# Prompt attention in a two-layer decoder step: the sliding branch's values summed in the other 64 PSUM partitions, in turn with the selected branch's, and added by VectorE

## The chip, the cores and the metric

The kernel runs on one core of a Trainium2 chip. The metric is the device time of one execution in microseconds; the median of three runs stands for a kernel. One further execution was taken by the hardware profiler, and every row below comes from it. The engines are called by the profile's names: PE is TensorE's matmuls, PEld its weight loads, DVE is VectorE, ACT is ScalarE, POOL is GpSimd, SP is SyncE, which issues most of the DMAs.

## The reference

The reference is one inference step of a two-layer hybrid decoder for a prompt group (512 tokens, one sequence) and a sample group (8 sequences, one token each). The part that matters here is the prompt group's sparse attention: 8 query heads of 64 channels share 2 key/value groups, and three branches are gated and added.

```python
p_c = masked_softmax(logits_c, dist_c >= 0)
o_c = jnp.einsum('btghn,bngd->btghd', p_c, cv)          # compressed blocks
...
o_s = jnp.einsum('bghtks,bgtksd->btghd', p_sel, vg)     # selected blocks
...
o_w = jnp.einsum('bghtl,blgd->btghd', p_w, vwc)         # sliding window
...
o = g[:, :, 0] * o_c + g[:, :, 1] * o_s + g[:, :, 2] * o_w
```

With 512 prompt tokens there are 8 blocks of 64 and 16 may be selected, and the window is 512, so that for the prompt both the selected and the sliding branch see every earlier token. The two have keys and values of their own. All of it is float32.

## The kernel before

All engines run their own instruction streams, written out by hand and kept in order by semaphores. For each layer the prompt's attention is one stage of 32 steps (`NSTEP`): four heads per group (`i`), two groups (`g`), four tiles of 128 queries (`t` = 0 to 3), with `t` running fastest. Step n works on 128 queries against `t + 1` tiles of 128 keys. `s = n % 2` picks one of two buffers.

TensorE's order in step n is: `turn(n)` transposes the softmaxed probabilities of both branches into PSUM (L1105, L1106); `score(n + 1)` computes the next step's logits (L1092 selected, L1094 sliding, L1095 compressed); a quarter of a merge gate's projection (`gate`, L1133, 8 matmul records of 260 columns); `values(n)`; a second quarter of a gate. The gate work has nothing to do with attention; it is placed there to fill TensorE's time while the softmax is computed. In the last step of a layer no gate work is left.

The group `g` decides which 64 partitions hold a head: `r` is that half, and the sliding branch's queries and keys were copied into the other half (`crossed`), so that L1092 and L1094 contract over different 64 partitions.

`values(n)` (L1108 to L1122) sums all three branches' values in one region, `pa[0][r, 0:128]`: 64 partitions (channels) by 128 queries. It first runs over the key tiles of the selected branch, then over those of the sliding branch (L1119, contraction over 128 keys, 64 weight columns, 128 moving columns), and ends with the compressed branch (L1122, 7 to 31 rows). The profile shows each float32 matmul as two records, each with its own weight load.

VectorE's order in step n is: `copy(n)` (L1189, half of the transposed probabilities to SBUF; ScalarE's L1237 takes the other half and then L1238 the compressed one), `read(n + 1)` (L1166 to L1171: bias and row maximum), `gate_take(n)` (L1210), `normalise(n + 1)` (L1176 to L1184: divide and gate), `keep(n)` (L1194: the sum from PSUM to `oac`). ScalarE takes the exponentials between `read` and `normalise` (L1229, L1230). The waits that matter: `turn(n)` waits for `probs`, which L1184 raises; `score(n + 1)` and `values(n)` wait for `o_read` up to n, which `keep(n - 1)` raises; `values(n)` also waits for `lg_read` of the next step (L1171) and for the copies; `keep(n)` waits for `pv`, raised by the last compressed matmul. `link` in VectorE's stream makes the engine wait until the linked instruction has written its result.

SyncE stores each finished gate (L1074) and loads weights (L279); at the end of the stage it waits for all stores to land. The stage ends when every engine has finished, and only then does the next stage begin.

Of the kernel before, what the change touches and what calls it, by code (L numbers as in the profile page):

```python
# [12 lines left out]
ALU = mybir.AluOpType  # L13
# [3 lines left out]
P = 128  # L17
# [11 lines left out]
N_HEADS, N_KV, HD = 8, 2, 64  # L29
# [88 lines left out]
def build(nc, A, O):  # L118
# [5 lines left out]
    def sem(name):  # L124
        s = owner[-1].enter_context(nc.semaphore(name))
        sems.append(s)
        return s
# [19 lines left out]
    def sb(scope, name, shape, dt=F32):  # L147

        seen[name] = seen.get(name, 0) + 1
        if seen[name] > 1:  # L150
            name = f"{name}_{seen[name]}"
        return scope.enter_context(nc.sbuf_tensor(name, shape, dt))

    with stack:
# [27 lines left out]
        pa = [stack.enter_context(nc.psum_tensor(f"pa{i}", [P, 512], F32)) for i in range(2)]  # L182
# [117 lines left out]
        def whole(e, v):  # L300

            e.wait_ge(raw_full[v % RING], landed(v))
# [475 lines left out]
        for L in range(DEPTH):  # L778
          with phase_semaphores():
# [5 lines left out]
            z, oac, u_c, us_c, w1, w2, b2row, cbias, gateT, k_new, nat_new, q_blk = (S[n] for n in (  # L785
                "z", "oac", "u_c", "us_c", "w1", "w2", "b2row", "cbias", "gateT", "k_new", "nat_new", "q_blk"))
            Z_K, Z_A, Z_C = 4, 10, 16
            upto_b2 = S["b2"]
            nat = sb(upto_b2, f"nat{L}", [P, 5, KV_W])
# [149 lines left out]
            with phase_semaphores(), ExitStack() as outer:  # L939
              with ExitStack() as scope:  # L940
                ck = sb(outer, "ck", [P, NCH])
                cv = sb(outer, "cv", [NCH, P])
# [78 lines left out]
              with ExitStack() as scope:  # L1021
# [10 lines left out]
                pT = sb(scope, "pT", [P, 2, 2, SEQ])  # L1032
                pTc = sb(scope, "pTc", [NCH, 2, P])
                toep_l = [sem("toep_l0"), sem("toep_l1")]
                logit, lg_read, expd, ptr, ptr_used, pv, o_read = (sem(n) for n in (
                    "logit", "lg_read", "expd", "ptr", "ptr_used", "pv", "o_read"))
# [7 lines left out]
                def step(n):  # L1044

                    i, k = divmod(n, STEPS)
                    g, t = divmod(k, QT)
                    return i, g, t, n % 2, slice(g * HD, (g + 1) * HD), (t + 1) * P, 7 + 8 * t

                def quanta(n):  # L1050

                    return range(min(EACH * (n + 1), 4 * NG), min(EACH * (n + 2), 4 * NG))
# [10 lines left out]
                with nc.Block() as block:  # L1063
# [19 lines left out]
                    @block.tensor  # L1083
                    def _(e):
                        def score(n):
                            i, g, t, s, r, w, nc_ = step(n)
                            if n:
                                e.wait_ge(lg_read, n)
                                if n >= 2:
                                    e.wait_ge(o_read, n - 1)  # L1090
                            q = z[r, i, t * P:(t + 1) * P]
                            e.matmul(pg[:, 0, 0, 0:w], q, z[r, Z_K + 2, 0:w], start=True, stop=True)  # L1092
                            x = slice((1 - g) * HD, (2 - g) * HD)
                            e.matmul(pg[:, 0, 1, 0:w], crossed[x, i, t * P:(t + 1) * P], crossed[x, HPG, 0:w], start=True, stop=True)  # L1094
                            e.matmul(pa[0][:, 2 * P:2 * P + nc_], q, ck[r, 0:nc_], start=True, stop=True).then_inc(logit, 1)  # L1095

                        def turn(n):
                            i, g, t, s, r, w, nc_ = step(n)
                            e.wait_ge(probs, n + 1)
                            if n:  # L1100
                                e.wait_ge(ptr_used, 2 * n)
                                e.wait_ge(ptc_used, n)
                            for b in range(2):
                                for kt in range(t + 1):
                                    e.transpose(pn[:, b, kt * P:(kt + 1) * P], s_lg[:, s, b, kt * P:(kt + 1) * P], ident[:])  # L1105
                            e.transpose(pa[1][0:nc_, 0:P], s_cm[:, s, 0:nc_], ident[:]).then_inc(ptr, 1)  # L1106

                        def values(n):  # L1108
                            i, g, t, s, r, w, nc_ = step(n)
                            if n + 1 < NSTEP:  # L1110
                                e.wait_ge(lg_read, n + 2)
                            e.wait_ge(ptr_used, 2 * n + 2)
                            if n:
                                e.wait_ge(o_read, n)
                            out = pa[0][r, 0:P]
                            for b in range(2):
                                for kt in range(t + 1):
                                    col = 128 * (3 if b == 0 else 5) + g * HD
                                    e.matmul(out, nat[:, kt, col:col + HD], pT[:, s, b, kt * P:(kt + 1) * P],  # L1119
                                             start=b == 0 and kt == 0, stop=False)  # L1120
                            e.wait_ge(ptc_used, n + 1)
                            e.matmul(out, cv[0:nc_, r], pTc[0:nc_, s, :], start=False, stop=True).then_inc(pv, 1)  # L1122

                        def gate(j):
                            u, part = divmod(j, 4)
                            h, late = divmod(part, 2)
                            v = vg + u
                            if part == 0:
                                whole(e, v)
                            if late == 0 and u:  # L1130
                                e.wait_ge(gate_read, 2 * u + h - 1)
                            for k in range(4 * late, 4 * late + 4):
                                mm = e.matmul(pg[:, 1, h, 0:HALF], w_raw[:, v % RING, k * P:(k + 1) * P], act_f[:, k, h * HALF:(h + 1) * HALF],  # L1133
                                              start=k == 0, stop=k == KC - 1)
                            if part == 1:
                                mm.then_inc(gate_half, 1)
                            if part == 3:
                                mm.then_inc(unit_done, 1)

                        e.wait_ge(ck_ready, 1)  # L1140
                        e.wait_ge(cv_ready, 1)
                        score(0)
                        for j in range(EACH):
                            gate(j)
                        for n in range(NSTEP):
                            turn(n)
                            if n + 1 < NSTEP:
                                score(n + 1)
                            for at_, j in enumerate(quanta(n)):
                                if at_ == 1:  # L1150
                                    values(n)
                                gate(j)
                            if len(quanta(n)) < 2:
                                values(n)

                    @block.vector
                    def _(e):
                        link = lambda x: dve_chain(e, x)
# [32 lines left out]
                        def keep(n):  # L1191
                            i, g, t, s, r, w, nc_ = step(n)
                            e.wait_ge(pv, n + 1)
                            e.tensor_copy(oac[r, i, t * P:(t + 1) * P], pa[0][r, 0:P]).then_inc(o_read, 1)  # L1194

                        def gate_take(n):

# [16 lines left out]
                        for n in range(NSTEP):  # L1214
                            copy(n)
                            if n + 1 < NSTEP:
                                read(n + 1)
                            gate_take(n)
                            if n + 1 < NSTEP:
                                normalise(n + 1)  # L1220
                            keep(n)
# [35 lines left out]
            with phase_semaphores(), ExitStack() as scope:  # L1257
# [13 lines left out]
                cv = sb(scope, "cvs", [P, NB, 2, P])  # L1271
# [938 lines left out]
            with ExitStack() as scope:  # L2210
                v0 = L * U_END
                c0 = L * CONV_END
                sq, t, ms, r = S["norm_c"]
# [186 lines left out]
```

## Time and profile before

| | us |
|---|---|
| median of 3 runs (lowest to highest) | 3238.15 (3236.55 to 3245.14) |
| the profiled execution's own time | 3238.64 |
| its span | 3236.9 |
| TensorE matmul busy in the span | 2912.6 |
| VectorE busy in the span | 1514.7 |
| one cycle of four steps (t = 0 to 3), of which there are 8 in a layer | 28.05 |

The span is the time from the first to the last instruction; 1.7 us of the execution lie around it. A matmul's record is longer than the time for which it holds the engine, because matmuls are pipelined: the distance from start to start is what counts. Idle time of VectorE and ScalarE costs nothing as long as TensorE is the one that is always late.

### The profile page before, as it was taken

The numbers are of one execution on the slowest core, as the hardware profiler recorded it, in microseconds if no ns is written. First come the engines' busy times: TensorE is split into PE (matmuls) and PEld (weight loads), VectorE is DVE, ScalarE is ACT, GpSimd is POOL, SyncE is SP. The second block draws the span as 40 slices with busy tenths as digits, with TensorE's granted clock in tenths as the row PEclk, the third lists the DMA queues.
The fourth block names the chain that finished last, engine by engine and source line by source line (L and its number), as shares of the span: only waits on it lengthen the run. The fifth ranks groups of instructions, "written<-read, shape, count | busy, mean of one in ns | idle before, by whom it ended". The sixth has DMA issues, their size and how long they took to land. (4 is left out here: it accounts for less than half of the span.)

```text
span 3236.9 us, 49048 instructions
## 1 busy us (share of the span) xinstructions
PE 2912.6 (90%) x18896; PEld 2600.6 (80%) x18896; DVE 1514.7 (47%) x3248; ACT 887.0 (27%) x1967; POOL 163.4 (5%) x118
## 2 busy tenths in 40 slices
PE   5989979989799788999989899799988978799997
PEld 3977767876698688999979677687767968799997
DVE  4345547767353325553243455576663331455523
ACT  1133326520122122222221333355001320322221
POOL 1000000000002012000020000000000110300001
PEclk8979999988699667999989799899888985799998
DMA  5331226533244011333332322455232340133331
GB/s 164 100 112 56 69 84 188 174 105 89 68 123 169 27 46 53 92 92 92 93 82 75 108 69 58 146 172 181 63 88 89 109 156 0 53 92 92 90 90 56
DMA packets 486397, 312.81 MB, mean 97 GB/s; under 512 B 111703, under 2 KB 464285, under 8 KB 485637
## 3 DMA queue, kind: packets, MB, share of 16 engines
q1 hardware_dynamic: 451604, 301.79, 31.3%
q10 hardware_dynamic: 34560, 7.88, 1.1%
q8 instruction: 151, 2.47, 0.3%
q14 instruction: 82, 0.66, 0.1%
HBM read 290.37 MB, written 28.07 MB: 98 GB/s over the span
## 5 line engine op out<-in xcount | busy, mean ns | idle before, releaser
L336 PE MATMUL pg<-act_hi,w_lo 128*128 128x260 f32 x2304 | 482.8, 292 | 71.5 <-DVE act_lo L427 46.1
L336 PE MATMUL pg<-act_lo,w_hi 128*128 128x260 f32 x2304 | 476.3, 289 | 0.0
L336 PE MATMUL pg<-act_hi,w_hi 128*128 128x260 f32 x2304 | 475.5, 289 | 0.0
L298 DVE TENSOR_TENSOR w_lo<-w_raw,w_hi 128x1024 fp32r<-128x1024 f32 x216 | 266.0, 1232 | 399.5 <-ACT w_hi L290 399.5
L336 PEld LDWEIGHTS pg<-act_hi,w_lo 128*128 128x128 f32 x2304 | 366.3, 195 | 80.6 <-DVE w_lo L298 36.5
L336 PEld LDWEIGHTS pg<-act_lo,w_hi 128*128 128x128 f32 x2304 | 367.6, 195 | 0.0
L336 PEld LDWEIGHTS pg<-act_hi,w_hi 128*128 128x128 f32 x2304 | 367.4, 195 | 0.0
L290 ACT CAST w_hi<-w_raw 128x1024 fp32r<-128x1024 f32 x216 | 225.9, 1046 | 416.1 <-PE pg L336 339.7
L1362 DVE COPY pair<-pg 64x256 f32<-64x256 f32 x512 | 218.5, 427 | 113.3 <-PE pg L1458 62.1
L1458 PE MATMUL pg<-pair,w 128*128 128x256 f32 x1024 | 264.4, 381 | 0.0
L1133 PE MATMUL pg<-act_f,w_raw 128*128 128x260 f32 x1024 | 263.3, 401 | 0.0
L1362 ACT COPY pair<-pg 64x256 f32<-64x256 f32 x512 | 186.8, 365 | 174.6 <-PE pg L1440 100.1
L1133 PEld LDWEIGHTS pg<-act_f,w_raw 128*128 128x128 f32 x1024 | 187.8, 193 | 36.6 <-issue 10.6
L1440 PE MATMUL pg<-ident,ring 128*128 128x128 f32 x1024 | 158.9, 280 | 37.3 <-DMA ring<-in_cache_kv 24.5
L1440 PEld LDWEIGHTS pg<-ident,ring 128*128 128x128 f32 x1024 | 121.9, 143 | 80.4 <-ACT pair L1362 31.7
L1458 PEld LDWEIGHTS pg<-pair,w 128*128 128x128 f32 x1024 | 175.4, 191 | 13.3
L1490 PE MATMUL pg<-act_f,w_raw 128*128 128x260 f32 x512 | 140.7, 437 | 3.3 <-DVE room L1816 2.6
L336 PE MATMUL pg<-hid_hi,w_lo 128*128 128x260 f32 x704 | 141.9, 283 | 0.0
L336 PE MATMUL pg<-hid_hi,w_hi 128*128 128x260 f32 x704 | 141.5, 282 | 0.0
L336 PE MATMUL pg<-hid_lo,w_hi 128*128 128x260 f32 x704 | 141.3, 282 | 0.0
L1490 PEld LDWEIGHTS pg<-act_f,w_raw 128*128 128x128 f32 x512 | 109.7, 219 | 31.1 <-issue 9.8
L373 POOL TENSOR_TENSOR sq_hi<-sq_hi 128x520 f32<-128x520 f32 x48 | 69.9, 1456 | 1117.7 <-ACT sq_hi L365 1116.1
(418 smaller groups left out, 4303.8 us busy)
## 6 DMA issues: line engine op xcount, KB each, us to landing
ring<-in_cache_kv SPq DMA_DIRECT2D x512, 128.0 KB, 2.3
w_raw<-in_w_ffn_in SPq DMA_DIRECT2D x88, 512.0 KB, 3.8
w_raw<-in_w_in SPq DMA_DIRECT2D x80, 512.0 KB, 4.0
cmem<-in_cache_mem SPq DMA_DIRECT2D x16, 1024.0 KB, 12.0
w_raw<-in_w_ffn_out SPq DMA_DIRECT2D x32, 512.0 KB, 3.6
gate_scratch<-z SPq DMA_DIRECT2D x32, 260.0 KB, 2.3
G<-gate_scratch SPq DMA_DIRECT2D x32, 260.0 KB, 5.3
win<-in_cache_win SPq DMA_DIRECT2D x16, 512.0 KB, 5.0
```

What stands on the lines that cost most here:

```text
L290: (e.copy(dst, src) if e is nc.scalar else e.tensor_copy(dst, src)).then_inc(whi_ready, 1)
L298: e.tensor_tensor(w_lo[:, n % 2, :], w_raw[:, v % RING, :], w_hi[:, n % 2, :].bitcast(F32), ALU.subtract).then_inc(w_ready, 1)
L336: mm = e.matmul(pg[:, ts, h, 0:wd], w[:, wk], x[:, k0 + k, at:at + wd], start=first and k == 0 and n == 0, stop=last and k == kn - 1 and n ...
L373: e.tensor_tensor(self.acc, self.acc, self.square_of(c), ALU.add).then_inc(sq_used, 2 if c == 1 else 1)
L1133: mm = e.matmul(pg[:, 1, h, 0:HALF], w_raw[:, v % RING, k * P:(k + 1) * P], act_f[:, k, h * HALF:(h + 1) * HALF], start=k == 0, stop=k == ...
L1362: mm = copy(pair[q * HD:(q + 1) * HD, j % 2, :, g, 32 * r:32 * r + 32], src[:, q])
L1440: mm = e.transpose(pg[:, 0, m % 2, x * P:(x + 1) * P], ring[:, n % 2, 4 * r + x, kv * P:(kv + 1) * P], ident[:])
L1458: mm = e.matmul(pg[:, 1, n % 2, kv * 256:(kv + 1) * 256], w1[:, kv, 2 * r + i, :], pair[:, m // 4 % 2, 2 * r + i, :, :].rearrange("p g n - ...
L1490: mm = e.matmul(pg[:, 1, h, 0:HALF], w_raw[:, v % RING, k * P:(k + 1) * P], act_f[:, k, h * HALF:(h + 1) * HALF], start=k == 0, stop=k == ...
```

## The change

In `values(n)` the sliding branch's matmuls write to the other 64 partitions of the same PSUM bank, `pa[0][x, 0:128]` with `x` the half that `r` is not, and the two branches take turns, key tile by key tile: selected, sliding, selected, sliding. The number of matmuls, their sizes and their operands stay the same. The compressed branch is added to the selected one's half as before. `keep(n)` then copies the selected half to `oac` and waits for that copy with `link`, and a new VectorE instruction adds the sliding half, from the other 64 partitions of PSUM, to `oac`; it now raises `o_read`.

```diff
--- before.py
+++ after.py
@@ -1112,14 +1112,15 @@
                             e.wait_ge(ptr_used, 2 * n + 2)
                             if n:
                                 e.wait_ge(o_read, n)
+                            x = slice((1 - g) * HD, (2 - g) * HD)
                             out = pa[0][r, 0:P]
-                            for b in range(2):
-                                for kt in range(t + 1):
+                            for kt in range(t + 1):
+                                for b in range(2):
                                     col = 128 * (3 if b == 0 else 5) + g * HD
-                                    e.matmul(out, nat[:, kt, col:col + HD], pT[:, s, b, kt * P:(kt + 1) * P],
-                                             start=b == 0 and kt == 0, stop=False)
+                                    e.matmul(out if b == 0 else pa[0][x, 0:P], nat[:, kt, col:col + HD], pT[:, s, b, kt * P:(kt + 1) * P],
+                                             start=kt == 0, stop=b == 1 and kt == t, skip_group_check=True)
                             e.wait_ge(ptc_used, n + 1)
-                            e.matmul(out, cv[0:nc_, r], pTc[0:nc_, s, :], start=False, stop=True).then_inc(pv, 1)
+                            e.matmul(out, cv[0:nc_, r], pTc[0:nc_, s, :], start=False, stop=True, skip_group_check=True).then_inc(pv, 1)
 
                         def gate(j):
                             u, part = divmod(j, 4)
@@ -1191,7 +1192,10 @@
                         def keep(n):
                             i, g, t, s, r, w, nc_ = step(n)
                             e.wait_ge(pv, n + 1)
-                            e.tensor_copy(oac[r, i, t * P:(t + 1) * P], pa[0][r, 0:P]).then_inc(o_read, 1)
+                            x = slice((1 - g) * HD, (2 - g) * HD)
+                            at_q = slice(t * P, (t + 1) * P)
+                            link(e.tensor_copy(oac[r, i, at_q], pa[0][r, 0:P]))
+                            e.tensor_tensor(oac[r, i, at_q], pa[0][x, 0:P], oac[r, i, at_q], ALU.add).then_inc(o_read, 1)
 
                         def gate_take(n):
```

## Rows read from the trace of the kernel before

**Rows 1.** The page's part 1: busy us (share), instructions.

```profile
PE 2912.6 (90%) x18896; PEld 2600.6 (80%) x18896; DVE 1514.7 (47%) x3248; ACT 887.0 (27%) x1967; POOL 163.4 (5%) x118
```

**Rows 2.** Windows view, one cycle of four steps; columns in the first row.

```profile
core 0: us, PE busy (x) PEld busy (x) DVE busy (x) ACT busy (x) POOL busy (x), PEclk, DMA share, GB/s
300.91:328.96 28.05, 28.05 (x161) 21.75 (x160) 14.11 (x64) 9.49 (x36) 0.00 (x0) 1.00 0.23 67
```

**Rows 3.** One line's instructions, L1119: ns min/median/max, first and last start us.

```profile
L1119 PE MATMUL pa<-pT,nat x640: 272/273/324, 248.1 to 2049.4; 128*64 128x128 f32 x160
```

**Rows 4.** Timeline, TensorE: start us, us, engine, line, what; (xN) records merged.

```profile
304.25 0.65 PE L1119 MATMUL pa<-pT,nat 128*64 128x128 f32 x4
310.61 1.09 PE L1119 MATMUL pa<-pT,nat 128*64 128x128 f32 x8
...
314.70 0.69 PE L1092 MATMUL pg<-z 64*128 64x512 f32 x1
314.71 0.69 PE L1094 MATMUL pg<-crossed 64*128 64x512 f32 x1
315.23 0.59 PE L1092 MATMUL pg<-z 64*128 64x512 f32 x1
315.66 0.30 PE L1095 MATMUL pa<-ck,z 64*128 64x31 f32 x2
...
317.84 1.52 PE L1119 MATMUL pa<-pT,nat 128*64 128x128 f32 x12
319.30 0.43 PE L1122 MATMUL pa<-pTc,cv 23*64 23x128 f32 x2
...
325.08 1.96 PE L1119 MATMUL pa<-pT,nat 128*64 128x128 f32 x16
```

**Rows 5.** Timeline, VectorE and weight loads: end of `normalise`, start of `turn`.

```profile
305.95 0.35 DVE L1184 TENSOR_SCALAR s_lg<-s_lg,coef 128x256 f32<-128x256 f32 x1
306.83 0.47 PEld L1105 LDWEIGHTS pn<-ident,s_lg 128*128 128x128 f32 x3
...
312.88 0.41 DVE L1184 TENSOR_SCALAR s_lg<-s_lg,coef 128x384 f32<-128x384 f32 x1
313.62 0.69 PEld L1105 LDWEIGHTS pn<-ident,s_lg 128*128 128x128 f32 x5
...
320.68 0.48 DVE L1184 TENSOR_SCALAR s_lg<-s_lg,coef 128x512 f32<-128x512 f32 x1
321.29 1.02 PEld L1105 LDWEIGHTS pn<-ident,s_lg 128*128 128x128 f32 x8
321.51 1.04 PE L1105 MATMUL pn<-ident,s_lg 128*128 128x128 f32 x8
...
326.27 0.28 DVE L1184 TENSOR_SCALAR s_lg<-s_lg,coef 128x128 f32<-128x128 f32 x1
...
328.96 0.36 PEld L1105 LDWEIGHTS pn<-ident,s_lg 128*128 128x128 f32 x2
```

**Rows 6.** Timeline, the stage's last step, layer 0.

```profile
462.97 0.69 DVE L1189 COPY pT<-pn 128x512 f32<-128x512 f32 x1 [1.21 <-PE pa L1106]
463.72 1.72 PEld L1119 LDWEIGHTS pa<-pT,nat 128*64 128x64 f32 x16 [1.05 <-DVE pT L1189]
464.48 0.32 SPq L1074 DMA_DIRECT2D gate_scratch<-z  x1
...
466.07 0.29 DVE L1194 COPY oac<-pa 64x128 f32<-64x128 f32 x1 [2.08 <-PE pa L1122]
```

**Rows 7.** One line's instructions, L1074: its DMAs.

```profile
DMA to landing us min/median/max: 2.1/2.3/2.4
```

**Rows 8.** Timeline, weight loads of the sample group's value matmuls.

```profile
775.50 0.77 PEld L1616 LDWEIGHTS pa<-psT,sel 128*64 128x64 f32 x12
```

**Rows 9.** Groups of VectorE by form, layer 0's stage: busy us, mean ns.

```profile
L1210 DVE TENSOR_TENSOR z<-pg,factor 128x260 f32<-128x260 f32 x32 | 13.6, 424 | 0.0
L1194 DVE COPY oac<-pa 64x128 f32<-64x128 f32 x32 | 9.1, 286 | 8.6 <-PE pa L1122 8.3
```

## The prediction

> **What bounds the kernel now.** I read the page's engine table first: TensorE's matmuls are busy for 90% of the span, VectorE for 47% [rows 1]. Then the windows view of the stage that the change touches, cut to one cycle of four steps: TensorE is busy for all of its 28.05 us, VectorE for half, and the granted clock is 1.00, the 2.4 GHz level [rows 2]. So a microsecond taken from TensorE here can be a microsecond of the program, as long as something else isn't late at once. The stage occurs in both layers, and the value matmuls are 640 records in all [rows 3], 40 in each of 16 cycles.
>
> Next the timeline of TensorE, for what a value matmul costs. The runs of 4, 8, 12 and 16 records last 0.65, 1.09, 1.52 and 1.96 us [rows 4]: each four more cost 0.44, so 0.109 us a record from start to start. This is streaming time of 128 columns, and the weight load of the next record is hidden in it. The block of a cycle is 40 × 0.109 = 4.4 us, 70 us over the program.
>
> Last, the question that decides how much of a saving counts: how late is `turn` of the next step after the probabilities that it needs? From the end of L1184 to the first weight load of L1105 it is 306.83 − 306.30 = 0.53 us for t = 1, 313.62 − 313.29 = 0.33 for t = 2, 321.29 − 321.16 = 0.13 for t = 3 and 328.96 − 326.55 = 2.41 for t = 0 [rows 5]. TensorE is the bound, but in three steps of four the softmax chain is only a little behind it.
>
> **What the change removes: streaming time.** The selected and the sliding matmul of a key tile now use different halves of the array's columns. If both halves stream at once, two records cost what one does. No row shows two column halves at work together, so I bound it. The nearest rows are those of `score`: the selected and sliding logits use different halves of the array's rows, and both start within 0.01 us (314.70, 314.71); the second pass of the two, 512 columns each, takes 315.66 − 315.23 = 0.43 us [rows 4], which is 4 × 0.109: the time of one. So the engine does run two tiles side by side in float32, and a pair of value records would cost 0.109 instead of 0.218. The weight loads could be the next limit: where matmuls are too short to matter, twelve loads of 128x64 follow each other in (0.77 − 0.14)/11 = 0.057 us [rows 8] (0.14 is one record's length), 0.115 for the two of a pair. A pair then saves 0.103 to 0.109 us, less up to 0.05 once a step for the first load of the second half (the two L1122 records start 0.43 − 0.27 = 0.16 apart, 0.05 over 0.11, for a first load of 64 columns [rows 4]). Steps have 2, 4, 6 and 8 pairs: 0.16 to 0.22, 0.36 to 0.44, 0.57 to 0.65 and 0.77 to 0.87 us.
>
> The other bound is no overlap (nothing saved), and a switch of halves that costs something (the second rival). I take the full overlap, since the rows nearest to it show exactly that for row halves.
>
> The Trainium skill gives a price between: "TensorE: Matmul & The Clock Gate", section "Measured speedup vs the span model", has 2.38 times for three column tiles. As an estimate from that page a pair would run 2.38/3 × 2 = 1.59 times faster, 0.137 us; no run here shows it, and by it the sum below would be some 20 us instead of 24.
>
> **What of it counts.** When TensorE comes to `turn` earlier it meets the softmax chain. The chain itself keeps its length: logits, L1166, exponentials, L1184 all hang on `turn` and `score`, not on `values`. How far can `turn` move? In the last step, where TensorE really waits, it starts 463.72 − 463.66 = 0.06 us after VectorE's copy [rows 6]. A weight load of 128 columns ahead of the first stream costs 0.10 (the first pass of `score` takes 0.53, the second 0.43 [rows 4]), so the first matmul of `turn` can run 0.16 after L1184. Now it starts 0.22 after its weight load (321.51 against 321.29 [rows 5]), thus 0.75, 0.55, 0.35 and 2.63 us after L1184 for t = 1, 2, 3 and 0. The room is 0.59, 0.39, 0.19 and 2.47. The values of t = 0 are ahead of the turn of t = 1, and so on:
>
> - t = 0: saves 0.16 to 0.22, room 0.59; I take 0.20.
> - t = 1: saves 0.36 to 0.44, room 0.39; 0.38.
> - t = 2: saves 0.57 to 0.65, room 0.19; 0.19. Here two thirds are lost, and the softmax of t = 3 is late next.
> - t = 3: saves 0.77 to 0.87, room 2.47; 0.83.
>
> A cycle gets 1.60 us shorter, 26.45 instead of 28.05. Over 16 cycles that is 25.6 us. The last step of each layer has no `turn` behind it: there the stage ends with SyncE's wait for the last store, issued at 464.48 and landing 2.1 to 2.4 us later [rows 6, 7], about 466.7, after `keep` ends at 466.36; the store hangs on a gate, not on the values. So I take off 2 × 0.83 and keep 23.9 us, with ends of 16 × 1.48 − 1.5 = 22.1 and 16 × 1.67 − 1.7 = 25.0.
>
> **What it adds: VectorE's work.** Each of 64 steps gets an addition of 64x128, one operand in PSUM. Its nearest rows are the copy of the same shape, 0.286 us, and the two-operand L1210 with 260 columns, 0.424 [rows 9]; I take 0.29, and with the wait that `link` adds (0.06 at most, as between engines [rows 6]) `keep` takes 0.6 to 0.75 instead of 0.29. That is 64 × 0.35 = 22 us of VectorE's time, which I cost at nothing for these reasons. `keep` comes after `normalise`, so the next `turn` is already released. Behind it on VectorE stand `copy` and `read`, and both wait for TensorE: `copy` for the end of `turn`, `read` for `score`. On TensorE the wait for `o_read` stands before `score`, behind `turn`. The shortest `turn` that the chain would hold up is that of t = 1: four transposes and the compressed one, 5 × 0.11 with 0.27 until the last has drained, 0.7 us and more after it begins, itself 0.16 after L1184; `keep` is done by 0.75. In t = 0 `turn` is shorter, but still 1.5 us away. If that cover failed, it would cost up to 0.35 in the steps bound by the chain. In the last step `keep` would end at 466.36 − 0.8 + 0.35, still ahead of the store. The new wait holds nothing but `copy` behind it.
>
> **The rivals.**
>
> *The halves don't overlap.* Both tiles need all 128 rows of the array, which the two halves of `score` do not; the streams may then go one after the other, 0.109 each as now. Nothing is saved, VectorE's addition stays hidden: 3238.6 to 3239 us. For it: no row shows two column halves at once. Against: two row halves do run at once.
>
> *Each switch of halves costs, and it gets slower.* Where TensorE changes from 128x64 value matmuls to the 23-row compressed one, the next record starts 319.30 − 319.09 = 0.21 after the last instead of 0.11, and its first stream is 0.05 late on top [rows 4] (319.09 is the end of the twelve less 0.27): 0.15 for a switch. If going from one column half to the other is such a switch, then 2(t + 1) − 1 of them fall in a step, 16 in a cycle, 256 in all: 38 us, nearly all on the path since TensorE is full, so 3277 us. It decides as soon as start to start goes over 0.109. Against it: from L1092 to L1094, also other tiles of the same size, it takes 0.01 [rows 4].
>
> A weaker form loses only the hidden weight load, 0.05 a record, 640 × 0.05 = 32 us, 3271 us. A rule of the Trainium skill points to this one: in "TensorE: Matmul & The Clock Gate", section "The mechanism" (of packing), weight loads overlap running matmuls only where the row groups differ, and here they never differ. The trace does not agree for one column half: 0.109 a record is too short for a load of 0.05 and a stream of 0.107 (0.43 × 128/512) in turn. The page "TensorEngine Tiling (Array Packing)", section "Key Properties", says that only a change of mode drains, which fits the 0.01.
>
> *The longer `keep` lands in the chain* in three steps of four: 48 × 0.35 = 17 us back, 3232 us.
>
> **How the numbers follow.** From the profiled execution's own 3238.64 us the forecast is 3214.7 us, 0.5 us above the median of the runs if read against that, which is less than their spread. Chances: the forecast, with an overlap of whatever degree above a half, 0.70; no overlap 0.19; a cost per switch, in both forms, 0.08; `keep` in the chain 0.03. The forecast's own range: half an overlap, 0.055 a pair, gives 0.11 + 0.22 + 0.19 + 0.44 a cycle, 16 × 0.96 − 0.9 = 14.5 us or 3224; if the chain gave way too, the full 0.22 + 0.44 + 0.65 + 0.87 would be 16 × 2.18 − 1.7 = 33 us or 3205.5, which I think unlikely; so 3209 to 3224. To leave out no more than two in ten the range must reach the case without overlap: 3209 to 3239.5. A difference under 0.3% (10 us) is about what a measurement of this kernel can't tell from none. Faster than that 0.70 (the forecast), the same 0.22 (no overlap, and `keep` in the chain), slower 0.08.
>
> **What would show it.** In the profile after: value records in pairs that start together, 16 records in about 1.1 us instead of 1.96; TensorE no longer full, waiting for L1184's line before `turn` in t = 2 and t = 3 and not before t = 0 or 1; a cycle of about 26.5 us; an addition of about 0.3 us, with `copy` still released by TensorE. The prediction is wrong if the records still start 0.109 or more apart, or if `turn` is found waiting before t = 1 as well.

## The result, and the profile after

| | median, us | runs | before, us | ratio, 95% interval |
|---|---|---|---|---|
| changed kernel | 3209.73 (3206.40 to 3210.61) | 3 | 3238.15 | 0.9904, 0.9879 to 0.9929 |
| changed kernel, measured again | 3215.13 (3212.94 to 3221.92) | 5 | 3238.84, 17 runs | 0.9927, 0.9914 to 0.9940 |

The change makes the kernel faster: the medians differ by 28 us in the first measurement (31 by its ratio, which is not that of the two medians) and by 24 us in the second. 3214.7 us was forecast. The profiles tell more precisely than the totals what the change itself is worth, so the engine table and one cycle of the stage come first (columns as in [rows 1, 2]):

```profile
PE 2874.8 (90%) x18896; PEld 2557.6 (80%) x18896; DVE 1534.1 (48%) x3312; ACT 887.9 (28%) x1967; POOL 163.5 (5%) x118
300.44:326.75 26.31, 26.11 (x161) 19.44 (x160) 15.29 (x68) 9.51 (x36) 0.00 (x0) 1.00 0.26 72
```

TensorE's busy time fell by 38 us [rows 1], and a cycle takes 26.31 us instead of 28.05 [rows 2]. TensorE is no longer busy for all of it: 0.20 us are idle, at the same granted clock of 1.00. VectorE has 15.29 us of work in a cycle, 1.2 more. The value matmuls, in the timeline of TensorE:

```profile
303.78 0.44 PE L1120 MATMUL pa<-pT,nat 128*64 128x128 f32 x4
309.93 0.66 PE L1120 MATMUL pa<-pT,nat 128*64 128x128 f32 x8
316.73 0.88 PE L1120 MATMUL pa<-pT,nat 128*64 128x128 f32 x12
323.73 1.09 PE L1120 MATMUL pa<-pT,nat 128*64 128x128 f32 x16
```

These are the blocks of 4, 8, 12 and 16 records that lasted 0.65, 1.09, 1.52 and 1.96 us [rows 4]. Each four more now cost 0.22 us: 0.109 us for a pair, where a single record had cost 0.109. The two column halves run side by side, and no loss is to be seen.

What came of it, step by step, is read from the start of the compressed branch's transpose (L1106), the last of each `turn`, in five steps in a row (t = 0, 1, 2, 3, 0); the kernel before, then the changed one:

```profile
301.35 0.27 PE L1106 MATMUL pa<-ident,s_cm 128*7 128x128 f32 x1
307.48 0.27 PE L1106 MATMUL pa<-ident,s_cm 128*15 128x128 f32 x1
314.50 0.27 PE L1106 MATMUL pa<-ident,s_cm 128*23 128x128 f32 x1
322.38 0.27 PE L1106 MATMUL pa<-ident,s_cm 128*31 128x128 f32 x1
329.40 0.27 PE L1106 MATMUL pa<-ident,s_cm 128*7 128x128 f32 x1
```

```profile
300.88 0.27 PE L1106 MATMUL pa<-ident,s_cm 128*7 128x128 f32 x1
306.80 0.27 PE L1106 MATMUL pa<-ident,s_cm 128*15 128x128 f32 x1
313.38 0.27 PE L1106 MATMUL pa<-ident,s_cm 128*23 128x128 f32 x1
321.04 0.27 PE L1106 MATMUL pa<-ident,s_cm 128*31 128x128 f32 x1
327.19 0.27 PE L1106 MATMUL pa<-ident,s_cm 128*7 128x128 f32 x1
```

The distances were 6.13, 7.02, 7.88 and 7.02; they are 5.92, 6.58, 7.66 and 6.15. The savings are 0.21, 0.44, 0.22 and 0.87 us, where the value blocks got 0.21, 0.43, 0.64 and 0.87 shorter. So three steps got all that TensorE saved, and that of t = 2 a third. Why, the waits of layer 0's stage (us in total, times, longest) and the turn of t = 3 tell:

```profile
PEld pn L1105 <- DVE s_lg L1185: 6.3, 16, 0.6
PE pn L1105 <- DVE s_lg L1185: 1.6, 8, 0.2
```

```profile
319.57 0.48 DVE L1185 TENSOR_SCALAR s_lg<-s_lg,coef 128x512 f32<-128x512 f32 x1
319.97 0.27 DVE L1197 COPY oac<-pa 64x128 f32<-64x128 f32 x1
320.11 0.86 PEld L1105 LDWEIGHTS pn<-ident,s_lg 128*128 128x128 f32 x8 [0.60 <-DVE s_lg L1185]
320.11 1.09 PE L1105 MATMUL pn<-ident,s_lg 128*128 128x128 f32 x8 [0.20 <-DVE s_lg L1185]
320.28 0.29 DVE L1198 TENSOR_TENSOR oac<-pa,oac 64x128 f32<-64x128 f32 x1
...
321.24 0.18 PEld L1092 LDWEIGHTS pg<-z 64*128 64x128 f32 x1 [0.20 <-issue]
```

In 16 of the layer's 32 steps (t = 2 and t = 3) the first weight load of `turn` now waits for the end of `normalise` (L1185), which it never did before. Only in the eight of t = 3 do the transposes themselves wait: in the turn of t = 2 the first one still starts 1.86 us after the gate block ahead of it (310.87 to 312.73), as before (311.98 to 313.84). In the turn of t = 3 L1185 ends at 320.05 and the weight load starts 0.06 later; in the kernel before TensorE came 0.13 after it by itself [rows 5]. The rows of L1197 and L1198 are the new work: the copy and the addition end at 320.57, well ahead of the scores at 321.24 that wait for them.

### The profile page after: what moved, and what is told of

It reads as the page before. It is cut to its first block and busy times, and to the rows that moved or that the text cites. A ratio compares the mean times of both kernels' runs of the same rounds, so it can differ in the third digit from the quotient of the medians.

```text
span 3204.6 us, 49112 instructions
## 1 busy us (share of the span) xinstructions
PE 2874.8 (90%) x18896; PEld 2557.6 (80%) x18896; DVE 1534.1 (48%) x3312; ACT 887.9 (28%) x1967; POOL 163.5 (5%) x118
## 3 DMA queue, kind: packets, MB, share of 16 engines
q10 hardware_dynamic: 34560, 7.88, 1.1%
```

## The experiments

The theory was: the overlap of the column halves gives all of the gain; it is cut where the softmax chain of the next step is late; VectorE's addition costs nothing. The rivals are named with each run. For each run one row is shown of how far the first and the last L1106 of layer 0 lie apart (the two last figures ahead of the semicolon, in us). For the two kernels known so far:

```profile
L1106 PE MATMUL pa<-ident,s_cm x32: 272/273/273, 245.2 to 462.7; 128*7 128x128 f32 x8, 128*15 128x128 f32 x8, 128*23 128x128 f32 x8, 128*31 128x128 f32 x8
```

```profile
L1106 PE MATMUL pa<-ident,s_cm x32: 272/273/273, 248.3 to 452.6; 128*7 128x128 f32 x8, 128*15 128x128 f32 x8, 128*23 128x128 f32 x8, 128*31 128x128 f32 x8
```

That is 217.5 and 204.3 us for 31 steps, 13.2 less; layer 1 gains as much, so the stages give 26 us of the 32 by which the two profiled spans differ.

### The size of the gain

The edit: none, the changed kernel again.

> The changed kernel once more, to size the gain. In the two profiles at hand the attention stage accounts for 2 x 13.07 = 26.1 us of the 32.2 us by which the spans differ; the rest lies before, between and after the stages, where no instruction was changed. Theory: only the 26 us are the change's own, and the rest is the difference between one execution and another in work that is the same, so the ratio comes out near 1 - 26/3238 = 0.992. Rival: the shorter stage also speeds up what follows it, and the ratio stays near 0.9900 (32 us).

The ratio is 0.9927 (0.9914 to 0.9940), 24 us, and the stage is the same to the tenth, 204.4 us:

```profile
L1106 PE MATMUL pa<-ident,s_cm x32: 272/273/273, 246.8 to 451.2; 128*7 128x128 f32 x8, 128*15 128x128 f32 x8, 128*23 128x128 f32 x8, 128*31 128x128 f32 x8
```

The profiled execution of this run was the slowest of its five, 3221.92 us; that of the changed kernel before it was the fastest of its three, 3206.40. Spans and mean granted clocks of the two:

```profile
core 0: 3204.6 us, clock 0.895
```

```profile
core 0: 3220.1 us, clock 0.890
```

The program is the same and so is its stage; 15.5 us of difference lie outside it, with a mean granted clock of 0.895 against 0.890. So single executions wander by several us in the work that the change does not touch. Where, the rows of layer 1 tell (the kernel before, the changed one, the changed one again):

```profile
L1106 PE MATMUL pa<-ident,s_cm x32: 272/273/273, 1829.2 to 2046.7; 128*7 128x128 f32 x8, 128*15 128x128 f32 x8, 128*23 128x128 f32 x8, 128*31 128x128 f32 x8
L1106 PE MATMUL pa<-ident,s_cm x32: 272/273/273, 1807.3 to 2011.6; 128*7 128x128 f32 x8, 128*15 128x128 f32 x8, 128*23 128x128 f32 x8, 128*31 128x128 f32 x8
L1106 PE MATMUL pa<-ident,s_cm x32: 272/273/273, 1819.5 to 2023.8; 128*7 128x128 f32 x8, 128*15 128x128 f32 x8, 128*23 128x128 f32 x8, 128*31 128x128 f32 x8
```

From the last L1106 of layer 0 to the first of layer 1 it is 1366.5 us before, and 1354.7 and 1368.3 in two executions of the changed kernel: this stretch added 12 us to the first difference between spans, and nothing to the second. The theory holds: the two stages give 26 us, and no lasting gain appears behind them. Rather the contrary: from the last L1106 of layer 1 to the end it is 1190.1 to 1190.2 us in the three profiles with one half (the kernel before, and two runs below) and 1192.8 to 1196.3 in all six with two halves. So 3 to 6 of the 26 us seem to be lost there again; that rests on one execution of each, and why is not shown.

### Where the overlap comes from

First the order alone, in the kernel before:

```diff
-                            for b in range(2):
-                                for kt in range(t + 1):
+                            for kt in range(t + 1):
+                                for b in range(2):
                                     col = 128 * (3 if b == 0 else 5) + g * HD
                                     e.matmul(out, nat[:, kt, col:col + HD], pT[:, s, b, kt * P:(kt + 1) * P],
```

> The kernel before, with the two branches taking turns key tile by key tile, but both still summed in the same 64 partitions, without the addition. Theory: the gain is the overlap of the two column halves, so the order alone is worth nothing: value records 0.109 us apart, a cycle of 28.05 us, the time of the kernel before within 3 us. Rival: it is the order of the operands that helps, and part of the 1.74 us a cycle appears here.

3239.35 us, ratio 1.0003 (0.9992 to 1.0014): nothing. The block of 16 records still takes 1.96 us, the stage 217.4:

```profile
327.11 1.96 PE L1119 MATMUL pa<-pT,nat 128*64 128x128 f32 x16
```

```profile
L1106 PE MATMUL pa<-ident,s_cm x32: 272/273/273, 247.3 to 464.7; 128*7 128x128 f32 x8, 128*15 128x128 f32 x8, 128*23 128x128 f32 x8, 128*31 128x128 f32 x8
```

Two places in PSUM are not enough for an overlap either: each of the transposes of `turn` writes to a place of its own, over all 128 columns of the array, and in the kernel before the eight of t = 3 still take 322.38 − 321.51 = 0.87 us, 0.109 each [rows 5].

Then the halves alone, in the changed kernel:

```diff
-                            for kt in range(t + 1):
-                                for b in range(2):
+                            for b in range(2):
+                                for kt in range(t + 1):
                                     col = 128 * (3 if b == 0 else 5) + g * HD
                                     e.matmul(out if b == 0 else pa[0][x, 0:P], nat[:, kt, col:col + HD], pT[:, s, b, kt * P:(kt + 1) * P],
```

> The changed kernel with its two column halves, but first all key tiles of the selected branch and then all of the sliding branch, so that neighbours in the stream are mostly of one half. Theory: TensorE takes matmuls nearly in order, so two halves overlap only where neighbours differ, once a step; the 16 records of t = 3 last about 1.85 us and a cycle about 27.6 us; over 20 us of the gain are lost. Rival: each half runs through its own row of work, whatever the order, and the time is that of the changed kernel, 26.3 us a cycle.

Neither came true. The blocks of 8, 12 and 16 records:

```profile
311.09 0.66 PE L1120 MATMUL pa<-pT,nat 128*64 128x128 f32 x8
317.90 1.15 PE L1120 MATMUL pa<-pT,nat 128*64 128x128 f32 x12
324.89 1.58 PE L1120 MATMUL pa<-pT,nat 128*64 128x128 f32 x16
```

```profile
L1106 PE MATMUL pa<-ident,s_cm x32: 272/273/273, 248.4 to 456.2; 128*7 128x128 f32 x8, 128*15 128x128 f32 x8, 128*23 128x128 f32 x8, 128*31 128x128 f32 x8
```

Eight records, four of one half and then four of the other, take 0.66 us, as short as in turn. With six and six it is 1.15 against 0.88, with eight and eight 1.58 against 1.09: 0.27 and 0.49 us longer, two and a half and four and a half records that ran alone. The starts of the single records agree: the second half sets in right behind the first record of the first half in the block of 8, behind the third in that of 12 and behind the fifth in that of 16, each time with three still to start. So TensorE does take matmuls for the free half from behind others that wait for the busy one, but only when few of these are left. The loss of t = 2 is hidden, since there the chain is late anyway; that of t = 3 shows, 207.8 us for the stage, 3.5 a layer. The time is 3224.32 us, ratio 0.9947 (0.9930 to 0.9963), so the halves alone give nearly three quarters of the gain in the stage (2 × 9.7 of 2 × 13.2 us) and the turns the rest.

### What cuts the gain at t = 2

The same edit on both kernels lets the transposes of the selected branch start as soon as that branch is normalised:

```diff
                         def turn(n):
-                            e.wait_ge(probs, n + 1)
...
                             for b in range(2):
+                                e.wait_ge(probs, 2 * n + 1 + b)
                                 for kt in range(t + 1):
...
-                            e.tensor_scalar(s_lg[:, s, 0, 0:w], s_lg[:, s, 0, 0:w], cf[:, 1:2], None, ALU.mult)
+                            e.tensor_scalar(s_lg[:, s, 0, 0:w], s_lg[:, s, 0, 0:w], cf[:, 1:2], None, ALU.mult).then_inc(probs, 1)
```

On the changed kernel:

> The changed kernel, but the transposes of the selected branch start as soon as that branch is normalised, and only those of the sliding branch wait for the last multiplication. Theory: in the changed kernel the step of t = 2 is held up by the softmax chain and gets only 0.23 of the 0.65 us that TensorE saves there; with the chain about 0.6 us shorter TensorE is full again and a cycle falls from 26.31 to 28.05 - 20 x 0.109 = 25.87 us, 16 x 0.44 = 7 us for the program. Rival: something on TensorE's own side (weight loads, the switch to and from the narrow tiles) takes the missing part, and this edit changes nothing: 26.3 us a cycle, same time as the changed kernel.

A cycle, and the step of t = 2 with the turn of t = 3 behind it (selected branch normalised by L1183, sliding by L1185):

```profile
298.99:324.89 25.90, 25.90 (x162) 19.58 (x161) 15.28 (x68) 9.49 (x36) 0.00 (x0) 1.00 0.26 75
```

```profile
311.86 0.27 PE L1106 MATMUL pa<-ident,s_cm 128*23 128x128 f32 x1
...
317.50 0.49 DVE L1183 TENSOR_SCALAR s_lg<-s_lg,coef 128x512 f32<-128x512 f32 x1
318.05 0.48 DVE L1185 TENSOR_SCALAR s_lg<-s_lg,coef 128x512 f32<-128x512 f32 x1
318.11 0.92 PEld L1105 LDWEIGHTS pn<-ident,s_lg 128*128 128x128 f32 x8
318.23 1.04 PE L1105 MATMUL pn<-ident,s_lg 128*128 128x128 f32 x8
319.10 0.27 PE L1106 MATMUL pa<-ident,s_cm 128*31 128x128 f32 x1
```

```profile
L1106 PE MATMUL pa<-ident,s_cm x32: 272/272/273, 247.6 to 448.6; 128*7 128x128 f32 x8, 128*15 128x128 f32 x8, 128*23 128x128 f32 x8, 128*31 128x128 f32 x8
```

The weight loads start at 318.11, while L1185 still runs until 318.53. The step of t = 2 takes 7.24 us (311.86 to 319.10) where it had taken 7.88 and 7.66: it now gets all of its 0.64. TensorE is busy for all of the cycle again, 25.90 of 25.90 us (25.87 was expected), and the stage takes 201.0 us, 3.3 a layer less than in the changed kernel. 3207.60 us, ratio 0.9898 (0.9883 to 0.9912), against 0.9927 (0.9914 to 0.9940) beside it: the fastest of the kernels here. On the kernel before:

> The same earlier start of the selected branch's transposes in the kernel before. Theory: there TensorE is always the late one, so a shorter chain is worth nothing: a cycle stays at 28.05 us, total within 3 us of the kernel before. Rival: the earlier start is a gain of its own, 7 us here too.

3240.49 us, ratio 0.9999 (0.9989 to 1.0010), and the stage is unchanged at 217.4:

```profile
L1106 PE MATMUL pa<-ident,s_cm x32: 272/272/273, 246.9 to 464.3; 128*7 128x128 f32 x8, 128*15 128x128 f32 x8, 128*23 128x128 f32 x8, 128*31 128x128 f32 x8
```

An edit that is worth nothing while TensorE is the late one is worth 7 us once it no longer is (twice 3.3 in the stages). That the softmax chain took the missing part of t = 2 is shown by this pair.

### What VectorE's addition costs

Left out, together with its wait, so that the sliding branch is missing from the result:

```diff
-                            link(e.tensor_copy(oac[r, i, at_q], pa[0][r, 0:P]))
-                            e.tensor_tensor(oac[r, i, at_q], pa[0][x, 0:P], oac[r, i, at_q], ALU.add).then_inc(o_read, 1)
+                            e.tensor_copy(oac[r, i, at_q], pa[0][r, 0:P]).then_inc(o_read, 1)
```

> The changed kernel without VectorE's addition and without the wait between copy and addition: the sliding branch's values are summed on TensorE but left out of the result. Theory: the 64 additions are hidden behind TensorE, so the cycle stays at 26.31 us and the time at that of the changed kernel. Rival: the longer step of VectorE lies in the softmax chain where that chain is the late one (t = 1 and 2), and leaving it out gives up to 0.35 us in these steps, 25.6 us a cycle, 11 us in all.

A cycle takes 26.32 us, with and without; VectorE's 1.2 us less of work brought nothing:

```profile
297.52:323.84 26.32, 26.12 (x162) 19.45 (x161) 14.12 (x64) 9.50 (x36) 0.00 (x0) 1.00 0.25 73
```

```profile
L1106 PE MATMUL pa<-ident,s_cm x32: 272/273/273, 245.1 to 449.5; 128*7 128x128 f32 x8, 128*15 128x128 f32 x8, 128*23 128x128 f32 x8, 128*31 128x128 f32 x8
```

The time of 3209.95 us, ratio 0.9917 (0.9893 to 0.9942), has an interval that takes in both measurements of the changed kernel; the stage, 204.4 us, decides. Then the other way, 0.64 us more:

```diff
+                            link(e.tensor_copy(oac[r, i, at_q], pa[0][r, 0:P]))
+                            link(e.tensor_copy(oac[r, i, at_q], pa[0][r, 0:P]))
                             link(e.tensor_copy(oac[r, i, at_q], pa[0][r, 0:P]))
```

> The changed kernel with the copy of the selected half made three times, each waiting for the one before, so that this step of VectorE takes 0.64 us longer; the result is the same. Theory: the addition has a cover of limited size. In the changed kernel it ends 0.32 to 0.45 us before the scores that wait for it when t = 2, 0.54 to 0.67 when t = 3, 0.52 to 0.65 when t = 1 and 1.4 or more when t = 0. With 0.64 more the scores of t = 2 come some 0.25 to 0.35 us later and those of t = 1 and 3 up to 0.15: a cycle of about 26.8 us, 8 us in all. Rival: VectorE has idle time enough (57% of the stage) and nothing changes, 26.31 us.

3225.00 us, ratio 0.9957 (0.9940 to 0.9974), 10 us slower than the changed kernel; the stage takes 209.7 us, 5.4 a layer more. A turn of t = 2:

```profile
313.18 0.28 DVE L1199 COPY oac<-pa 64x128 f32<-64x128 f32 x1
313.50 0.29 DVE L1200 TENSOR_TENSOR oac<-pa,oac 64x128 f32<-64x128 f32 x1
313.91 0.18 PEld L1092 LDWEIGHTS pg<-z 64*128 64x128 f32 x1 [0.50 <-issue]
313.94 0.66 PE L1092 MATMUL pg<-z 64*128 64x512 f32 x1 [0.25 <-DVE oac L1200]
```

```profile
L1106 PE MATMUL pa<-ident,s_cm x32: 272/273/273, 246.8 to 456.5; 128*7 128x128 f32 x8, 128*15 128x128 f32 x8, 128*23 128x128 f32 x8, 128*31 128x128 f32 x8
```

The addition (L1200) ends at 313.79, and the scores' weight load starts 0.12 later: TensorE waits for it now (the releaser in brackets). So the addition is free because its cover is larger than it is, not because VectorE has idle time (57% is VectorE's busy share of the changed kernel's stage, 124.84 us of 220, and not its idle one as the expectation has it); beyond it some 0.4 us are left in t = 2, as the expectation reckoned from the changed kernel's trace. The price, 10.8 us in the two stages, is somewhat more than the 8 expected.

## Why the prediction was right in its mechanism, and the step that failed

The step that failed is a size, the term for what of the saving counts: 1.60 us a cycle was put down and 1.74 measured, mostly because the weight load ahead of `turn`, taken as 0.10 us, costs 0.05, and for the rest because t = 0 and t = 3 were put at means of bounds whose upper one came true. Added to this, the lower end of the range had no term for the spread of the executions.

- **The overlap, full.** Right, and for the reason given: the row halves of the scores were a good model of the column halves. The forecast for a pair was 0.109 to 0.115 us; it is 0.109, and no extra load is to be seen at the head of a block (4 records take 0.44, twice 0.109 less than 0.65). The price estimated from the Trainium skill's page "TensorE: Matmul & The Clock Gate", section "Measured speedup vs the span model", 0.137 a pair, is not what this trace shows.
- **What counts of it.** The mechanism was right: the step of t = 2 is held up by the softmax of t = 3, shown by the pair of kernels with the earlier transposes. Its size was too small in two steps: t = 1 got 0.44 where 0.38 was put down, t = 2 0.22 where it was 0.19. The term at fault is the weight load ahead of `turn`, taken as 0.10 us from the scores. It is 0.05: the eight transposes of t = 3 take 1.09 us when they start on an idle engine, 1.04 when the load is done behind other work [rows 5]. In the scores the load comes with a change from tiles of 128 rows to tiles of 64, which `turn` behind a gate does not have; how much of the 0.10 is the load's is not shown. The room was some 0.04 larger by this, and t = 1 was not held up at all.
- **t = 0 and t = 3.** 0.21 and 0.87 against 0.20 and 0.83, which were means between two bounds; the upper bound was true.
- **The last step.** Right that it gives nothing: the last store is issued at 454.56 and the addition ends at 455.77, before 456.7, the earliest at which the store can land [rows 7]. The next stage's first instruction starts 5.65 us after that store before the change (470.13) and 5.67 after it (460.23).

```profile
454.56 0.32 SPq L1074 DMA_DIRECT2D gate_scratch<-z  x1
...
455.49 0.28 DVE L1198 TENSOR_TENSOR oac<-pa,oac 64x128 f32<-64x128 f32 x1
```

- **The sum.** 1.74 us a cycle instead of 1.60, so 26 us instead of 23.9. That the second measurement, 24 us, lies on the forecast is chance.
- **VectorE's addition.** Right at nothing: 0.29 us forecast, 0.28 to 0.29 measured, `keep` 0.60 us. Its cover was rightly named.
- **The rivals.** No overlap, a price per switch of halves and `keep` in the chain all fell: a pair takes 0.109 us, which leaves no room for a price per switch, and leaving the addition out changes nothing. By the Trainium skill's rule that weight loads overlap running matmuls only where the row groups differ (same page, section "The mechanism") the weaker form of the second would have come true; the trace does not agree with it here, since a pair takes 0.109 us.
- **The range.** Its lower end failed. The median of the first three runs, 3209.73, lies 0.7 us above its lower end of 3209, and the ratio of that measurement, 0.9904 × 3238.15 = 3207 us, lies below it. The range was built from the costs of the change alone, 3209 to 3224 for its own case, which leaves 5.7 us below the forecast; 3209 itself comes from no sum (25.0 us of gain give 3213.6, the full saving gives 3205.5). It had no term for the wandering of the executions, though the three runs of before were spread over 8.6 us. With 26 us for the change and a few us of that, 3207 is an ordinary outcome: in the profiled execution the stretch between the stages alone was 12 us shorter, which the other execution of the same program did not repeat.

## What to carry to other kernels

Sum two accumulations with half-width outputs in the two halves of the PSUM partitions, taking turns in the instruction stream, and TensorE can run both in the time of one, as it did here for float32 matmuls of 128x64; the price is an addition on an engine that must have room for it at that point in the chain, not merely idle time. Before counting such a saving, measure in each step how far the next wait is behind TensorE: here it took 0.42 of 0.64 us in one step of four, and a reordering that was worth nothing before got it back. And give a forecast's range the spread of the runs on top of the bounds of its costs.

## What the runs showed of the hardware that was not expected

- Two float32 matmuls of 128x64, both over all 128 rows, run fully side by side in the two column halves: 0.109 us a pair of 128 columns, like one alone. The prediction had only the row halves to go by.
- TensorE starts matmuls for a free column half ahead of earlier ones that wait for the other half: four records and then four of the other half take 0.66 us, as in turn; it does so only when three records of the first half have still to start (1.15 us for six and six, 1.58 for eight and eight). That this is a limit on how far it looks ahead is inferred from these three blocks.
- A weight load of 128 columns ahead of the transposes delays the first stream by 0.05 us (1.09 against 1.04 for eight); ahead of the scores, where the tile changes too, it is 0.10.
